# Fused two-model block, f32 on one core: GpSimd takes the low parts of four weight chunks in each attention, and spatial mixing runs in two parts

## The chip, the cores and the metric

One core of a Trainium2 chip runs the whole program. The metric is the device time of one execution in microseconds. The kernel before: median 2059.55 us of 3 runs (2058.70 to 2060.14).

## The reference

Two models run one after the other on 512 tokens of width 1024, in f32. The first is one hybrid layer (dilated attention, a gated linear recurrence, a merge). The second has two layers over x (512 tokens) and a context (256 tokens); the change lies in these. Each layer does:

```python
zx = split(modulate(rms_norm(x)) @ w_in, 10)         # a_val a_gate q k v u sv bg cg xin, 256 wide each
y_a = silu(layer_norm(depthwise_conv(a_val * sigmoid(a_gate)) + b))       # 31 taps
w   = softmax(q1 @ k1.T) - lam * softmax(q2 @ k2.T)                       # 4 heads, keys: context and x
y_b = rms_norm(w @ v) * (1 - lam_init)
s   = einsum('gpq,bcqgd->bcpgd', w_s, layer_norm(gelu(sv))) + b_s         # spatial mixing, chunks of 128
y_c = gelu(u) * s
y_d = bg * depthwise_conv(cg * xin)                                       # 3 taps
x  += gate * (concat(y_a, y_b, y_c, y_d) @ w_out)
x  += gate2 * (relu(modulate(rms_norm(x)) @ w1) ** 2 @ w2)
```

In layer 0 the context passes through the same steps; in layer 1 it only gives keys and values.

## The kernel before

**Products and weight chunks.** Every f32 product is made of three reduced-precision ones: high weight x high input, high weight x low input, low weight x high input. The weights come in chunks of 128 x 2048 (`wst`). For chunk n, SyncE loads `raw`, ScalarE copies it to `whi` (`split`, L2346, reduced precision), VectorE subtracts `wlo = raw - whi` (`split`, L2568, in place of `raw`), and TensorE waits for both counts, `w_hi` and `w_lo`, in `weights(n)`. Both counts go up by one per chunk, in order. There are three places for `raw`/`wlo`, two for `whi`; ScalarE can copy chunk n once TensorE is through with n-2, so high and low parts of n are made while TensorE works on n-1.

**Attention beside projections.** In each layer, chunks base to base+4 give the parts that attention and the long convolution need. Chunks base+5 to base+9 are worked in 80 k-steps (16 a chunk, 8 for each half c), and before each k-step g `fill(g)` puts in other TensorE work by a table (`Plan`, L161 on): `scores`, `turn` (transposes of the weights), `values` and `joined` of attention units, and the steps of the layer norm and of spatial mixing. Layer 0 has 20 units (5 a head), layer 1 has 16. The first three heads' units (`run(0, p.cut)`) start at k-step 6, the last head's (`run(p.cut, p.units)`) at 68 or 66. Between them lie `means` (k-step 53 or 45), `variances`, `spread` and spatial mixing (`s_mixed`, k-step 62 or 58).

**A unit v on three engines.** TensorE writes the scores of both softmaxes to PSUM (L689 to L692, L710). VectorE reduces their maxima (`maxima`, L1530, L1533), ScalarE takes exponentials into `prob` (L1083), VectorE combines both halves (`combine`: L1547, L1548, L1553), TensorE transposes the result (L721), ScalarE copies it to `ptd` (L1127), TensorE multiplies with v (L735), ScalarE copies pairs to `o_pair` (`kept`, L1099), TensorE transposes them (`joined`, L749), ScalarE scales them into `onat`. The scores of unit v+1 wait for the exponentials of unit v (one pair of PSUM tiles).

**What VectorE does in a unit**, in its order (`layer_dve`, `run`):

```python
combine(v)
if v + 1 < v1: maxima(v + 1, p.parts - 1)
splits = unit_weights(1 if two else 2)      # a due chunk's low part, whole (layer 0) or by halves
if v0 == 0: conv((1 if two else 0) if splits else 2)
if v in late: late[v]()
```

`conv` does steps of the 31-tap convolution (L1398), 62 in all; what is left after the units is done in one go before `means` (62 must be done by then). Chunks base+6 to base+9 come due in turn as ScalarE has evicted the chunk two before. base+9's low part is done between the two runs by `weights_due` in the norm's section, base+10's in the second run as `late[p.cut + 2]`.

**Spatial mixing.** `s_mixed` on TensorE waits for `snat` (`s_nat`) and for both products `yca * mixing` (`m_t`, L1630), since it overwrites that PSUM tile; then it does 48 (layer 1: 32) small matmuls (L793) into `mixing[l]` (c = 1) and `turned[l]` (c = 0). VectorE adds and multiplies (L1639, L1644), c = 1 first. The first scores after it wait for `sg_added`, since they overwrite the tile of c = 1 in layer 0; the first transposes overwrite that of c = 0.

**GpSimd** adds squares for the norms (L1973), makes low parts of the context's input (L1978) and issues a few loads; in attention, after `roped`, it issues the loads of `wsT` and `bsg` and then waits for the next norm's squares.

Of the kernel before, what the change touches and what calls it, by code (L numbers as in the profile page):

```python
# [72 lines left out]

BEHIND_NORM = (C_L + N_WIN + N_WOUT + 1, C_L + N_L + 1, C_L + N_L + N_WIN + N_WOUT + 1)
# [235 lines left out]
def build(nc, wst, mst, cbt, vec, xrs, xin, cin, gst, cst, msk, rop, row, sgw, sgb, out):  # L310
    with ExitStack() as ctx:
# [327 lines left out]
        def layer(pe, l, gemm, norm_sums, norm_spread, wait_high, wait_low, weights, step, half_gemm,  # L639
# [32 lines left out]
            def scores(v):  # L672
# [10 lines left out]
                if v == p.cut:  # L683
                    pe.wait_ge(sg_added, 2 * l + 1)
# [17 lines left out]
            def scores_part(v, i):  # L702


                h, j = v // p.per, v % p.per
                st = stack[h % 2]
                q, o = st[:, i, j * P:(j + 1) * P], parted[1][i]
                if i and v:
                    pe.wait_ge(q_e, p.part_done(v - 1, 1))
                pe.matmul(o[:, 0:T], q, st[:, 2 + i, 0:T], start=True, stop=True)  # L710
                pe.matmul(o[:, T:TX], q, st[:, 2 + i, T:TX], start=True, stop=True).then_inc(q_s, 1)

            def turn(v):
                pe.wait_ge(q_w, u0 + v + 1)
                pe.wait_ge(q_pt, u0 + v)
                if v == p.cut:
                    pe.wait_ge(sg_added, 2 * l + 2)
                for b in range(6 if v % p.per < 4 else 4):
                    if b == 4:
                        pe.wait_ge(q_on, u0 + v - p.second(v))  # L720
                    last = pe.transpose(turned[l][:, b * P:(b + 1) * P], prob[:, v % 2, 0, b * P:(b + 1) * P], ident)  # L721
                last.then_inc(q_t, 1)
# [62 lines left out]
            def s_mixed():  # L785
                pe.wait_ge(s_nat, l + 1)
                pe.wait_ge(m_t, 2 * l + 2)
                for c in (1, 0):
                    for j in range(nj):
                        for g in (2 * c, 2 * c + 1):  # L790
                            half = 64 * (g % 2)
                            o = (turned[l], mixing[l])[c][half:half + 64, j * P:(j + 1) * P]
                            last = pe.matmul(o, snat[:, j, 64 * g:64 * g + 64], wsT[:, g, :], start=True, stop=True)  # L793
                    last.then_inc(s_mix, 1)

            def fill(g):
# [19 lines left out]
                if g == p.mix:  # L816
                    s_mixed()
# [164 lines left out]
        def layer_act(act, l, split, split_quarter, norm_square, norm_root, norm_high, mod_shift, half_square, half_root,  # L982
# [156 lines left out]
            def run(v0, v1, late=None):  # L1139
# [5 lines left out]
                for v in range(v0, v1):  # L1145
                    if v + 1 < v1:
                        exp(v + 1, 0)
                    elif late:
                        late()
                    if v > v0:  # L1150
                        kept(v - 1)
                    if v + 1 < v1:
                        exp(v + 1, 1)
                    if v > v0:
                        scaled(v - 1)
                    if p.turned(v) < 80:
                        out(v)
                    weights_due()
# [185 lines left out]
        def layer_dve(dve, link, l, split, split_half, norm_inverse, norm_scale, modulate, modulation, coefficients,  # L1344
# [117 lines left out]
            def weights_due():  # L1462


                if due[0] is not None:
# [6 lines left out]
            def unit_weights(parts):  # L1472


                if due[0] is None:
                    return False
# [10 lines left out]
            def split_part(n, i):  # L1487
# [7 lines left out]
                if i:  # L1495
                    ins.then_inc(w_lo, 1)
                else:
                    link(ins)

# [134 lines left out]
            for i, (c, ps) in enumerate(((1, mixing[l]), (0, turned[l]))):  # L1634
                dve.wait_ge(s_mix, 2 * l + i + 1)
                if i:
# [9 lines left out]
                                         p.cut + 2: lambda: split(base + N_WIN), p.cut + 3: lambda: sub_norm(0)})  # L1646
# [319 lines left out]
        def _(pool):  # L1966
# [17 lines left out]

            pool.wait_ge(at_out, 16)
# [12 lines left out]
            for l in range(L2):  # L1998
# [7 lines left out]
                pool.dma_start(bsg[:], sgb[l]).then_inc(ld_sg, 16)  # L2006
                for k in range(1, KT - 1 if l == 0 else KT - 2):
# [997 lines left out]
```

## Time and profile before

| what | value |
|---|---|
| median of 3 runs | 2059.55 us |
| profiled execution, own time | 2057.66 us |
| its span | 2055.9 us |
| granted clock of TensorE, mean | 0.998 |
| TensorE busy | 2016.3 us (98%) |
| VectorE busy | 1273.5 us (62%) |
| ScalarE busy | 797.9 us (39%) |
| GpSimd busy | 72.4 us (4%) |
| low parts on VectorE (L2568) | 128 x 2.293 us |

PE is TensorE, DVE VectorE, ACT ScalarE, POOL GpSimd. In a row of a timeline the first number is the start in us from the span's start, the second the duration of the (merged) instructions; brackets give the engine's idle time before it and what ended it. Layer 0 of the second model runs its attention from about 698 to 862 us, layer 1 from about 1537 to 1656.

### The profile page before, as it was taken

The numbers are of one execution on the slowest core, as the hardware profiler recorded it, in microseconds if no ns is written. First come the engines' busy times: TensorE is split into PE (matmuls) and PEld (weight loads), VectorE is DVE, ScalarE is ACT, GpSimd is POOL, SyncE is SP. The second block draws the span as 40 slices with busy tenths as digits, with TensorE's granted clock in tenths as the row PEclk, the third lists the DMA queues.
The fourth block names the chain that finished last, engine by engine and source line by source line (L and its number), as shares of the span: only waits on it lengthen the run. The fifth ranks groups of instructions, "written<-read, shape, count | busy, mean of one in ns | idle before, by whom it ended". The sixth has DMA issues, their size and how long they took to land.

```text
span 2055.9 us, 26623 instructions
## 1 busy us (share of the span) xinstructions
PE 2016.3 (98%) x11176; PEld 1711.0 (83%) x11176; DVE 1273.5 (62%) x1720; ACT 797.9 (39%) x1140; POOL 72.4 (4%) x81
## 2 busy tenths in 40 slices
PE   7999999999999999999999999999999999999998
PEld 6989888778888988788888888888887788888887
DVE  8476866867747996737546455464699846344443
ACT  4433334494343465534113122132537634232231
POOL 0000000000030000030000000001100010000001
PEclk9999999999999999999999999999999999999999
DMA  9543523634421531223223233232354232322321
GB/s 327 204 158 124 205 103 128 194 114 166 176 101 64 172 103 72 73 95 113 103 103 123 93 116 110 103 123 92 121 167 111 73 111 84 103 85 100 103 97 67
DMA packets 55623, 250.76 MB, mean 122 GB/s; under 512 B 6512, under 2 KB 12800, under 8 KB 37328
## 3 DMA queue, kind: packets, MB, share of 16 engines
q1 hardware_dynamic: 53472, 244.38, 34.6%
q0 software_dynamic: 592, 2.46, 0.3%
q10 hardware_dynamic: 1440, 2.24, 0.3%
q8 instruction: 88, 1.44, 0.3%
q14 instruction: 31, 0.25, 0.0%
HBM read 232.00 MB, written 12.06 MB: 119 GB/s over the span
## 4 chain that ended last, share of the span: by engine, by line
PE 55%; DVE 4%; issue 1%; ACT 1%; DVEq 0%; ACTq 0%
PE banks L2185 52%; DVE small L1530 1%; DVE prob L1553 0%; DVE aconv L1398 0%; PE banks L669 0%; PE banks L668 0%; PE banks L667 0%; DVE small L1533 0%; PE banks L735 0%; PE banks L721 0%; DVE dconv L1514 0%; DVE hxl L2617 0%; DVE ntx L2612 0%; PE banks L710 0%; PE banks L2113 0%
## 5 line engine op out<-in xcount | busy, mean ns | idle before, releaser
L2185 PE MATMUL banks<-hxh,whi_f 128*128 128x512 f32 (+1 forms) x1464 | 581.4, 397 | 7.8 <-ACT hxh L2386 3.6
L2185 PE MATMUL banks<-hxh,wlo_f 128*128 128x512 f32 (+1 forms) x1464 | 570.7, 390 | 0.0
L2185 PE MATMUL banks<-hxl,whi_f 128*128 128x512 f32 (+1 forms) x1464 | 555.1, 388 | 0.2 <-DVE hxl L2647 0.2
L2568 DVE TENSOR_TENSOR wlo_f<-raw_f,whi_f 128x2048 fp32r<-128x2048 f32 x128 | 293.6, 2293 | 175.1 <-ACT whi_f L2346 174.8
L2346 ACT ACTIVATE whi_f<-raw_f 128x2048 fp32r<-128x2048 f32 x130 | 248.0, 1908 | 298.1 <-PE banks L2185 279.9
L2185 PEld LDWEIGHTS banks<-hxh,whi_f 128*128 128x128 f32 x1464 | 276.0, 189 | 78.2 <-issue 21.1
L2185 PEld LDWEIGHTS banks<-hxh,wlo_f 128*128 128x128 f32 x1464 | 275.8, 188 | 58.2
L2185 PEld LDWEIGHTS banks<-hxl,whi_f 128*128 128x128 f32 x1464 | 274.6, 188 | 54.9 <-DVE hxl L2647 0.9
L2185 PE MATMUL banks<-fxh,wlo_f 128*128 128x512 f32 (+1 forms) x528 | 205.3, 389 | 0.0
L2185 PE MATMUL banks<-fxh,whi_f 128*128 128x512 f32 (+1 forms) x528 | 204.3, 387 | 0.0
L2185 PE MATMUL banks<-fxl,whi_f 128*128 128x512 f32 (+1 forms) x528 | 203.4, 385 | 0.0
L1684 DVE SCALAR_TENSOR_TENSOR xT<-banks,small,xT 128x512 f32<-128x512 f32 x76 | 56.8, 750 | 235.2 <-PE banks L2185 235.2
L1298 ACT ACTIVATE relu<-banks 128x768 f32<-128x768 f32 (+1 forms) x64 | 45.1, 705 | 283.2 <-PE banks L2185 283.2
L1759 DVE TENSOR_TENSOR fsq<-relu 128x768 f32<-128x768 f32 (+1 forms) x64 | 52.8, 824 | 165.0 <-ACT relu L1298 165.0
L2185 PE MATMUL banks<-hch,whi_f 128*128 128x256 f32 x464 | 132.5, 286 | 0.6 <-ACT svn L1039 0.6
L2185 PE MATMUL banks<-hch,wlo_f 128*128 128x256 f32 x464 | 131.0, 282 | 0.0
L2185 PE MATMUL banks<-hcl,whi_f 128*128 128x256 f32 x464 | 130.4, 281 | 0.0
L2185 PEld LDWEIGHTS banks<-fxh,whi_f 128*128 128x128 f32 x528 | 99.3, 188 | 22.4
L2598 DVE SCALAR_TENSOR_TENSOR mvr<-mvr,c2b 128x1024 f32<-128x1024 f32 x96 | 117.2, 1220 | 0.0
L2185 PEld LDWEIGHTS banks<-fxl,whi_f 128*128 128x128 f32 x528 | 99.2, 188 | 21.2
L2185 PEld LDWEIGHTS banks<-fxh,wlo_f 128*128 128x128 f32 x528 | 99.3, 188 | 20.2
L1398 DVE SCALAR_TENSOR_TENSOR aconv<-gpad,vecs,aconv 128x798 f32<-128x798 f32 (+1 forms) x120 | 99.8, 894 | 0.0
(361 smaller groups left out, 3112.1 us busy)
## 6 DMA issues: line engine op xcount, KB each, us to landing
raw_f<-in_wst SPq DMA_DIRECT2D x133, 1024.0 KB, 4.9
mvr<-in_mst SPq DMA_DIRECT2D x120, 512.0 KB, 5.8
stack<-qk_parts SPq DMA_DIRECT2D x36, 192.0 KB, 6.8
x_kept<-xT SPq DMA_DIRECT2D x2, 2048.0 KB, 10.0
raw_f<-in_wst SPq DMA_DIRECT2D x8, 384.0 KB, 5.7
xT<-x_kept SPq DMA_DIRECT2D x2, 1536.0 KB, 8.8
qk_parts<-qk_h SPq DMA_DIRECT2D x3, 768.0 KB, 3.8
qk_parts<-qk_l SPq DMA_DIRECT2D x3, 768.0 KB, 3.6
```

Of the source, the lines that this page charges most:

```text
L1298: act.activation(relu[:, c, 0:wx], acc[:, c, 0:wx], ACT.Relu).then_inc(acc_free[c], 1)
L1398: ins = dve.scalar_tensor_tensor(aconv[:, c, 0:wc], gpad[:, c, tap:tap + wc], w, aconv[:, c, 0:wc], ALU.mult, ALU.add)
L1530: dve.tensor_reduce(dnm[:, z + part:z + part + 1], parted[l][part], AX_X, ALU.max, negate=True).then_inc(q_m, 1)
L1684: ins = dve.scalar_tensor_tensor(x_, acc[:, c, o:o + w], small[:, bass.ds(2 * t + g0, 1)], x_, ALU.mult, ALU.add)
L1759: dve.tensor_tensor(fsq[:, c, 0:wx], relu[:, c, 0:wx], relu[:, c, 0:wx], ALU.mult).then_inc(f_sq, 1)
L2185: last = pe.matmul(o, (wh, wl)[w][:, k, c, :], r[part][:, k, :], start=(k == order[0] and parts is not LOW and (w, part) == (0, 0)), stop= ...
L2346: act.activation(whi[n % 2 if n > N_FIRST else n][:], raw[w_place(n)][:], ACT.Copy).then_inc(w_hi, 1)
L2568: dve.tensor_tensor(wlo[r][:], raw[r][:], whi[n % 2 if n > N_FIRST else n][:].bitcast(F32), ALU.subtract).then_inc(w_lo, 1)
L2598: dve.scalar_tensor_tensor(w, w, 1.0, c2[:, 1], ALU.mult, ALU.mult, accum_out=mvc[:, col + 1:col + 2]).then_inc(mv_used, 1)
```

## The change

GpSimd makes the low parts of chunks base+6 to base+9 of both layers (`weights_low`), behind its loads for mixing; VectorE skips them (`GP_LOWS`) and so does two convolution steps in those units. VectorE waits for `w_lo` before it makes base+10's. `s_mixed` is two parts: c = 0 (into `turned[l]`) at k-step `p.mix` without the wait for `m_t`, c = 1 (into `mixing[l]`) at `p.mix + 1`; VectorE takes them in that order. The first scores of the last head wait for both adds in layer 0; in layer 1 only their second part does; the first transposes wait for the first add. In layer 0's second run ScalarE does `kept(v - 1)` before the next unit's exponentials.

```diff
@@ scores (TensorE)
-                if v == p.cut:
-                    pe.wait_ge(sg_added, 2 * l + 1)
+                if v == p.cut and l == 0:
+                    pe.wait_ge(sg_added, 2)
@@ scores_part (layer 1)
+                if i and v == p.cut:
+                    pe.wait_ge(sg_added, 2 * l + 2)
@@ turn
                 if v == p.cut:
-                    pe.wait_ge(sg_added, 2 * l + 2)
+                    pe.wait_ge(sg_added, 2 * l + 1)
@@ s_mixed
-            def s_mixed():
-                pe.wait_ge(s_nat, l + 1)
-                pe.wait_ge(m_t, 2 * l + 2)
-                for c in (1, 0):
-                    for j in range(nj):
...
-                    last.then_inc(s_mix, 1)
+            def s_mixed(c):
+                if c == 0:
+                    pe.wait_ge(s_nat, l + 1)
+                else:
+                    pe.wait_ge(m_t, 2 * l + 2)
+                for j in range(nj):
...
+                last.then_inc(s_mix, 1)
@@ fill
-                if g == p.mix:
-                    s_mixed()
+                if p.mix <= g <= p.mix + 1:
+                    s_mixed(g - p.mix)
@@ layer_act, run
+                    copied_first = two and v0 == p.cut and v > v0
+                    if copied_first:
+                        kept(v - 1)
                     if v + 1 < v1:
                         exp(v + 1, 0)
                     elif late:
                         late()
-                    if v > v0:
+                    if v > v0 and not copied_first:
                         kept(v - 1)
@@ layer_dve
             def weights_due():
-                if due[0] is not None:
+                if due[0] is not None and due[0] - base not in GP_LOWS:
...
             def unit_weights(parts):
-                if due[0] is None:
+                if due[0] is None or due[0] - base in GP_LOWS:
                     return False
...
+            def next_low(n):
+                dve.wait_ge(w_lo, n - N_FIRST)
+                split(n)
...
-            for i, (c, ps) in enumerate(((1, mixing[l]), (0, turned[l]))):
+            for i, (c, ps) in enumerate(((0, turned[l]), (1, mixing[l]))):
...
-                                         p.cut + 2: lambda: split(base + N_WIN), p.cut + 3: lambda: sub_norm(0)})
+                                         p.cut + 2: lambda: next_low(base + N_WIN), p.cut + 3: lambda: sub_norm(0)})
@@ gpsimd
+GP_LOWS = (6, 7, 8, 9)
+            def weights_low(n):
+                pool.wait_ge(w_hi, n + 1 - N_FIRST)
+                pool.wait_ge(w_lo, n - N_FIRST)
+                pool.tensor_tensor(wlo[n % W_RING][:], raw[n % W_RING][:], whi[n % 2][:].bitcast(F32), ALU.subtract
+                                   ).then_inc(w_lo, 1)
...
                 pool.dma_start(bsg[:], sgb[l]).then_inc(ld_sg, 16)
+                for j in GP_LOWS:
+                    weights_low(C_L + l * N_L + j)
```

## Rows read from the trace of the kernel before

**Rows 1.** the page, part 1: busy time, share of span and instructions of each engine

```profile
PE 2016.3 (98%) x11176; PEld 1711.0 (83%) x11176; DVE 1273.5 (62%) x1720; ACT 797.9 (39%) x1140; POOL 72.4 (4%) x81
```

**Rows 2.** busy time by stretch, both attentions: length, PE, PEld, DVE, ACT, POOL

```profile
698.00:862.00 164.00, 156.16 (x1135) 135.62 (x1135) 133.46 (x178) 100.41 (x220) 0.00 (x0) 1.00 0.29 87
1537.00:1656.00 119.00, 112.67 (x761) 90.62 (x761) 103.28 (x159) 83.55 (x158) 0.00 (x0) 1.00 0.35 105
```

**Rows 3.** waits of PE from 690 to 870 us: total, times, longest

```profile
PE banks L689 <- ACT prob L1083: 2.9, 6, 0.8
```

**Rows 4.** timeline of PE: start, duration, then idle before it and its releaser

```profile
807.43 2.84 PE L793 MATMUL banks<-wsT,snat 128*64 128x128 f32 x48 [1.79 <-DVE yca L1630]
834.01 0.33 PE L749 MATMUL banks<-consts,o_pair 128*128 128x128 f32 x1 [1.12 <-ACT o_pair L1099]
1600.02 1.96 PE L757 MATMUL banks<-aconv,consts 128*128 128x512 f32 x4 [0.60 <-DVE aconv L1398]
```

**Rows 5.** groups of instructions on POOL, shapes apart: busy, mean ns

```profile
L1973 POOL TENSOR_TENSOR nsq<-nsq 128x512 f32<-128x512 f32 x23 | 29.7, 1293 | 742.3 <-ACT nsq L2360 672.6 <-ACT nsq L2526 61.2 <-ACT nsq L1323 8.5
L1973 POOL TENSOR_TENSOR nsqm<-nsqm 128x256 f32<-128x256 f32 x6 | 4.4, 737 | 3.5 <-ACT nsqm L2360 3.5
```

**Rows 6.** timeline of DVE and POOL where the two overlap, outside attention

```profile
559.80 0.26 DVE L2668 TENSOR_TENSOR small<-mvc,vecs 128x96 f32<-128x96 f32 x1
1456.19 1.40 DVE L2668 TENSOR_TENSOR small<-mvc,vecs 128x96 f32<-128x96 f32 x1
1456.16 1.30 POOL L1973 TENSOR_TENSOR nsq<-nsq 128x512 f32<-128x512 f32 x1 [8.48 <-ACT nsq L1323]
1480.17 0.48 DVE L2612 SCALAR_TENSOR_TENSOR ntc<-cT,small,banks 128x256 f32<-128x256 f32 x1 [1.16 <-POOL hcl L1978]
1480.35 0.74 POOL L1978 TENSOR_TENSOR hcl<-ntc,hch 128x256 fp32r<-128x256 f32 x1 [0.21 <-ACT ntc L2389]
```

**Rows 7.** timeline of ACT: the high halves that four of the moved subtractions wait for

```profile
725.12 1.95 ACT L2346 ACTIVATE whi_f<-raw_f 128x2048 fp32r<-128x2048 f32 x1
759.46 1.91 ACT L2346 ACTIVATE whi_f<-raw_f 128x2048 fp32r<-128x2048 f32 x1
1560.86 1.92 ACT L2346 ACTIVATE whi_f<-raw_f 128x2048 fp32r<-128x2048 f32 x1
1584.03 1.90 ACT L2346 ACTIVATE whi_f<-raw_f 128x2048 fp32r<-128x2048 f32 x1
```

**Rows 8.** timeline of DVE at those places

```profile
727.54 2.00 DVE L1398 SCALAR_TENSOR_TENSOR aconv<-gpad,vecs,aconv 128x798 f32<-128x798 f32 x2
731.93 1.76 DVE L1533 TENSOR_REDUCE small<-banks 128x2 f32<-128x1536 f32 x1 [0.72 <-PE banks L692]
733.60 2.28 DVE L2568 TENSOR_TENSOR wlo_f<-raw_f,whi_f 128x2048 fp32r<-128x2048 f32 x1
759.67 1.76 DVE L1533 TENSOR_REDUCE small<-banks 128x2 f32<-128x1536 f32 x1 [0.90 <-PE banks L692]
1563.14 1.41 DVE L1398 SCALAR_TENSOR_TENSOR aconv<-gpad,vecs,aconv 128x512 f32<-128x512 f32 x2
1564.60 0.96 DVE L1530 TENSOR_REDUCE small<-banks 128x1 f32<-128x768 f32 x1
1587.51 0.96 DVE L1530 TENSOR_REDUCE small<-banks 128x1 f32<-128x768 f32 x1 [0.89 <-PE banks L711]
```

**Rows 9.** timeline of PE: transposes and scores that use DVE's results there

```profile
736.33 0.48 PE L689 MATMUL banks<-stack 128*128 128x512 f32 x1
1567.47 0.82 PE L721 MATMUL banks<-consts,prob 128*128 128x128 f32 x6
1592.21 0.82 PE L721 MATMUL banks<-consts,prob 128*128 128x128 f32 x6
```

**Rows 10.** lines L1083 (exponentials) and L1553 (combining), ns min/median/max

```profile
L1083 ACT ACTIVATE prob<-banks,small x64: 887/902/926, 701.0 to 1635.5; 128x768 f32<-128x768 f32 x64
L1553 DVE SCALAR_TENSOR_TENSOR prob<-prob,small x40: 476/1018/1021, 703.5 to 1638.0; 128x768 f32<-128x768 f32 x32, 128x256 f32<-128x256 f32 x8
```

More of the change, by code:

```diff
@@ L783, in spread @@
                 last.then_inc(m_bc, 1)
-            def s_mixed():
-                pe.wait_ge(s_nat, l + 1)
-                pe.wait_ge(m_t, 2 * l + 2)
-                for c in (1, 0):
-                    for j in range(nj):
[L790 to L793, printed above, removed]
-                    last.then_inc(s_mix, 1)
+            def s_mixed(c):
[4 more added lines that the diff above has]
+                for j in range(nj):
+                    for g in (2 * c, 2 * c + 1):
+                        half = 64 * (g % 2)
+                        o = (turned[l], mixing[l])[c][half:half + 64, j * P:(j + 1) * P]
+                        last = pe.matmul(o, snat[:, j, 64 * g:64 * g + 64], wsT[:, g, :], start=True, stop=True)
+                last.then_inc(s_mix, 1)
             def fill(g):
```

## Prediction, made blind

> **What bounds the kernel now.** I read the page first: TensorE is busy for 98% of the span [rows 1], so only its idle time can be won, and any delay that reaches it is paid in full. The edit touches the two stretches in which TensorE runs the attention units between k-steps of projections. There TensorE is idle for 164.00 - 156.16 = 7.8 us in the first layer and 119.00 - 112.67 = 6.3 us in the second [rows 2]. That 14.2 us is the ceiling of any gain. VectorE is busy for 133 of 164 and 103 of 119 us, GpSimd not at all [rows 2]. So VectorE is the second bound here: its order of reduce, combine and convolution paces the units.
>
> Next I read what TensorE waited for. In the first layer it waits 2.9 us in six pieces for the exponentials before scores (longest 0.8) [rows 3]; the two long ones follow units in which VectorE also did a weight subtraction. The single gaps are 1.79 us at the spatial mixing, 1.12 us for `o_pair`, and in the second layer 0.60 us for the last convolution [rows 4].
>
> **The parts.**
>
> *Relief on VectorE.* Eight subtractions of 2.28 us leave its queue. In the first layer a second convolution step (1.0 us) takes the place of each inside a unit, so 1.3 us per unit come free; worth about 1.5 us of the 2.9 us above, if nothing else changes. In the second layer each subtraction was cut in halves that stood in for two convolution steps of nearly the same length; what comes free is the tail of convolutions in front of the means: -0.6 [rows 4]. The last chunk of each layer was subtracted beside other waits of VectorE: 0.
>
> *Spatial mixing.* Half of the 48 matmuls (2.84 us in all) no longer waits for `yca`, so 1.4 us of work fills the 1.79 us gap, and the other half comes a k-step later when `yca` is there. VectorE takes each half as it comes: its two passes start earlier by about as much. -1.5 in the first layer. The second layer had no gap there: 0, plus a restart of some 0.1. Dropping the wait in front of the second layer's first scores: 0, since they did not wait.
>
> *`o_pair` before the next exponential.* It can remove up to 1.12 us, but the next scores wait for the same exponentials, and VectorE's subtraction of the output projection's first chunk stays in that unit: -0.3, with bounds -1.1 and +0.2. In the last unit the copy now stands ahead of the first `y_high`, which waits with it: within the same bounds.
>
> *GpSimd's own time.* The trace has no subtraction of 128x2048 there. Its adds take 737 ns for 256 columns and 1293 for 512 [rows 5], so 2.17 ns a column and, for 2048, 1.29 + 1536 x 0.00217 = 4.6 us, double VectorE's. It starts when ScalarE has the high half, and the chunk is needed a whole chunk later (ready at 1585.93 + 4.6 = 1590.5, needed after 1600.02): no lateness of weights. GpSimd's queue holds nothing else between the loads for mixing and the norm's adds after attention. No DMA is added or moved; the loads still wait for TensorE's chunk alone. VectorE's new wait, in front of the output projection's chunk, is for a count that GpSimd reaches with the chunk TensorE is already working on: 0.
>
> *What GpSimd does to VectorE.* This decides. A VectorE operation of 96 columns takes 0.26 us alone; with a GpSimd add that began 0.03 us before it, it took 1.40 us and ended 0.13 us after that add's end [rows 6]. Both its inputs lie in SBUF. A VectorE operation with one input in PSUM ran beside a GpSimd subtraction in its usual 0.48 us [rows 6]. So while GpSimd runs, VectorE's operations on two SBUF tensors stand still, for the whole of GpSimd's instruction. In the units that is the convolution and the combining; the reduces read PSUM. Eight holds of 4.6 us lie in a stretch where VectorE is nearly always busy, and what is blocked heads a queue with the next reduce behind it.
>
> The Trainium skill (GPSIMD Engine Reference, Specifications) says contention arises with VectorE instructions in a 2-port mode "or with two SBUF inputs". Its Advanced Engine Details (VectorE Performance Modes) names "2p Vector instructions" alone, a mode that the skill's VectorE page denies to `tensor_tensor`; by that narrower note none of this would block, and the sum would be that of rival 1. The 1.40 us row speaks for the first.
>
> Now each hold, starting as ScalarE's high half ends [rows 7]:
>
> - First layer, second moved chunk: hold 727.1 to 731.7. The convolutions that started at 727.54 [rows 8] end at 733.7 instead; combining (1.02 us and two small operations, 1.3) ends at 735.1, and the reduce of 731.93 starts there: +3.2. The scores at 736.33 [rows 9] need that reduce (1.76) and two exponentials of 0.90 [rows 10]: 738.7, +2.4. The subtraction at 733.60 is gone, which gives back its wait: net **+1.8**.
> - First layer, third: high half ready at 761.37, VectorE's reduce ends at 761.43: a race. If GpSimd gets in after one convolution, as above without the head start: +3.0. If only at the next reduce, it costs nothing, the relief stays: -0.6. The trace shows no contest against back-to-back VectorE operations. I take **+1.5**.
> - Second layer, second: hold 1562.9 to 1567.4. Convolutions of 1563.14 end at 1568.8, the reduce of 1564.60 starts there (+4.2), combining ends at 1571.0, the transposes of 1567.47 slip by 3.5, and the next scores a little more: **+3.9**.
> - Second layer, third: GpSimd gets in at 1586.6, behind the running convolutions. The reduce of 1587.51 is free, its combining ends at 1592.6 or, if GpSimd came between the convolutions, 1593.8; the transposes at 1592.21 slip by 0.5 to 1.7 and the last unit's by more, 2.5 to 3.4: **+2.2**.
> - The other four: the first chunk's hold in either layer ends about when the first combining becomes due (VectorE waits there for the first exponentials), the fourth's in the first layer falls in an idle stretch, in the second on one `ug` product. Between 0 and 1 each; together **+0.9**.
>
> Sum: 1.8 + 1.5 + 3.9 + 2.2 + 0.9 - 0.6 - 1.5 - 0.3 = **+7.9 us**. The 1.5 of relief is inside the first two items. Against the profiled execution (2057.66 us, span 2055.9) that is 2065.6; the median of the runs, 2059.55, lies 1.9 above it, so the forecast in its terms is **2067.5 us**. With the first layer's race lost and the upper ends throughout it is some +13 (2072.5); with TensorE's slack absorbing half of the holds, +3.5 (2063).
>
> **Rivals.**
>
> 1. *No blocking.* GpSimd's subtraction runs beside VectorE's work, and only the savings stand: -1.5 (relief) -0.6 -1.8 (mixing, gap closed) -0.7 (`o_pair`) = -4.6, 2055.0. For it: VectorE is second bound and loses 18 us of work. Against it: the 1.40 us row. It decides if hold times of convolutions beside GpSimd stay at 1.0 us. Chance 0.16.
> 2. *Blocking, but cancelled.* VectorE keeps its turn through back-to-back operations, GpSimd gets in at the reduces, and the slack between combining and transposing swallows the rest (1588.5 + 1.3 = 1589.8 against 1592.21 is 2.4 us, 1566.9 against 1567.47 is 0.6 [rows 8, 9]); losses of some 4.5 meet savings of 4.5: 2059.5, within 0.2%. For it: the third item's lower branch. Against: the holds are longer than either slack. Chance 0.12.
> 3. *Weights late.* GpSimd, stalled in turn by VectorE, delivers a chunk after TensorE wants it; it would have to lose over 9 us for that. Chance 0.02, 2075.
>
> **Numbers.** The forecast, blocked convolutions, has 0.70; its own range is 2063 to 2072.5. The whole range has to reach past rival 2 towards rival 1: 2055.5 to 2072.5. 0.2% is 4.1 us, about what a measurement can tell from no change. Faster by more: rival 1 mostly, 0.15. Within: rival 2 and the forecast's low end, 0.15. Slower: 0.70.
>
> **What the new profile would show.** GpSimd: eight subtractions of 4.4 to 4.8 us. VectorE: in the units of chunks 7 and 8, a convolution or combining of 3 to 5 us in place of 1.0. TensorE: new waits of 2 to 4 us for `prob` at the transposes or for exponentials near 738 and 1568, no gap at 807, none at 1600. The forecast is wrong if those VectorE operations keep their 1.0 us, or if they stretch and TensorE's idle time in the two stretches does not grow.

## The result: 0.6% slower, and the profile after

The changed kernel takes 2072.57 us (median of 16 runs, 2061.92 to 2076.59), the kernel before, run beside it, 2060.57 us (16 runs, 2057.86 to 2062.51). The ratio is 1.006, with a 95% interval of 1.0045 to 1.0074: 12 us slower. Forecast were 2067.5 us and slower with a chance of 0.70; the measured time lies 5.1 us above that and just outside the range (2072.5). In most kernels of this case some executions lie some ten us below the rest (4 of these 16; of the kernel before none of the 16 here, and 18 of the 87 that ran beside the experiments); the medians below leave them in. The profiled execution took 2072.57 us, with a span of 2070.8 us and a mean granted clock of 0.995 (before 2057.66, 2055.9, 0.998).

The page after, part 1, beside [rows 1]:

```profile
PE 2021.7 (98%) x11176; PEld 1714.1 (83%) x11176; DVE 1272.3 (61%) x1710; ACT 797.8 (39%) x1140; POOL 110.4 (5%) x89
```

GpSimd has eight instructions and 38 us more. VectorE has ten instructions fewer, yet loses only 1.2 us where eight subtractions of 2.29 us should have saved 18.3: its other instructions together became 17 us longer. TensorE executes the same matmuls and is busy 5.4 us longer.

Busy time by stretch after, the two attentions of [rows 2] and then three short stretches (columns as there; the third number from the right is the granted clock):

```profile
698.00:870.00 172.00, 161.01 (x1139) 139.08 (x1138) 133.92 (x175) 101.10 (x220) 19.15 (x4) 0.97 0.28 83
1545.00:1671.00 126.00, 115.13 (x760) 91.63 (x761) 101.81 (x153) 83.47 (x158) 18.87 (x4) 0.99 0.33 99
740.00:744.00 4.00, 4.00 (x15) 3.43 (x15) 3.51 (x4) 1.93 (x4) 0.00 (x0) 0.57 0.00 0
775.00:779.00 4.00, 2.83 (x9) 2.08 (x8) 3.68 (x6) 2.76 (x6) 0.00 (x0) 0.50 0.02 4
1580.00:1583.00 3.00, 3.00 (x9) 2.42 (x9) 2.93 (x6) 2.50 (x5) 0.00 (x0) 0.50 0.00 0
```

The stretches are 8 and 7 us longer. TensorE is idle in them for 11.0 and 10.9 us, against 7.8 and 6.3. And where the clock stood at 1.00 in both before, it is at half, 1.2 instead of 2.4 GHz, in three short stretches (3.4, 6.8 and 3.4 us long).

Timeline of VectorE and GpSimd after, at the places of [rows 8]:

```profile
727.74 4.58 POOL L2005 TENSOR_TENSOR wlo_f<-raw_f,whi_f 128x2048 fp32r<-128x2048 f32 x1 [23.66 <-ACT whi_f L2371]
728.13 6.00 DVE L1407 SCALAR_TENSOR_TENSOR aconv<-gpad,vecs,aconv 128x798 f32<-128x798 f32 x2
765.26 6.36 DVE L1407 SCALAR_TENSOR_TENSOR aconv<-gpad,vecs,aconv 128x798 f32<-128x798 f32 x2
765.36 5.41 POOL L2005 TENSOR_TENSOR wlo_f<-raw_f,whi_f 128x2048 fp32r<-128x2048 f32 x1 [33.04 <-ACT whi_f L2371]
1570.97 4.60 POOL L2005 TENSOR_TENSOR wlo_f<-raw_f,whi_f 128x2048 fp32r<-128x2048 f32 x1 [19.34 <-ACT whi_f L2371]
1571.26 5.52 DVE L1407 SCALAR_TENSOR_TENSOR aconv<-gpad,vecs,aconv 128x512 f32<-128x512 f32 x2
1599.25 5.07 POOL L2005 TENSOR_TENSOR wlo_f<-raw_f,whi_f 128x2048 fp32r<-128x2048 f32 x1 [23.68 <-ACT whi_f L2371]
1600.76 0.96 DVE L1545 TENSOR_REDUCE small<-banks 128x1 f32<-128x768 f32 x1 [0.89 <-PE banks L714]
1601.63 0.15 DVE L1562 RECIPROCAL small<-small 128x2 f32<-128x2 f32 x1
1601.82 2.51 DVE L1563 SCALAR_TENSOR_TENSOR small<-small 128x1 f32<-128x1 f32 x1
```

Two convolution steps took 2.00 and 1.41 us before; beside GpSimd's subtraction they take 6.00 and 5.52. If both steps run after the hold, it ended at 734.13 - 2.00 = 732.13 and at 1576.78 - 1.41 = 1575.37, that is 4.4 us after GpSimd's start both times: nearly the whole of its 4.6. At 765.36 GpSimd came behind the first of two steps issued back to back, was recorded 0.8 us longer, and got in before the second: the race that the prediction left open was lost. Beside the last subtraction shown, a reduce that reads PSUM takes its usual 0.96 us ([rows 8]), a reciprocal with one input passes in 0.15 us, and the one-element operation with two inputs right behind it takes 2.51 us (0.22 at other places). An operation with one input in PSUM and one in SBUF, at 1627.18 beside the subtraction that started at 1626.89, took 0.69 us as it does without one. These rows carry more than the 0.48 us row of [rows 6], which had begun 0.18 us ahead of GpSimd's instruction.

Timeline of TensorE after, its gaps, with ScalarE's row in front of the first:

```profile
738.99 0.52 ACT L1116 ACTIVATE onat<-banks,small 128x64 f32<-128x64 f32 x2
739.55 0.44 PE L724 MATMUL banks<-consts,prob 128*128 128x128 f32 x2 [2.61 <-ACT onat L1116]
773.06 0.87 PE L724 MATMUL banks<-consts,prob 128*128 128x128 f32 x6 [2.02 <-DVE prob L1568]
776.63 0.79 PE L690 MATMUL banks<-stack 128*128 128x512 f32 x1 [1.17 <-ACT prob L1089]
1579.09 0.89 PE L724 MATMUL banks<-consts,prob 128*128 128x128 f32 x6 [3.34 <-DVE prob L1568]
1607.75 0.44 PE L724 MATMUL banks<-consts,prob 128*128 128x128 f32 x2 [1.64 <-ACT onat L1124]
```

These are transposes and scores that stand behind a held VectorE. In two of the rows the combination itself goes straight to TensorE (`prob`). In the first it goes the longer way round: four of a unit's six transposes ran at 736.34, the other two wait in `turn` for `onat`, and ScalarE made `onat` (738.99 to 739.51) only behind the exponentials (from 737.22), which waited for the reduce that VectorE ended at 737.18, behind the held convolution and the combination. The row of 1.64 us is of the same kind. The gaps of 1.79 and 1.12 us of [rows 4] are gone from their places. The half-clock stretches lie right behind the gaps of 2.61, 2.02 and 3.34 us.

### The profile page after: what moved, and what is told of

Same layout as the page of the kernel before. It is cut to its first block, busy times and chain, and to the rows that moved or that the text cites. A ratio compares the mean times of both kernels' runs of the same rounds, so it can differ in the third digit from the quotient of the medians.

```text
span 2070.8 us, 26629 instructions
## 1 busy us (share of the span) xinstructions
PE 2021.7 (98%) x11176; PEld 1714.1 (83%) x11176; DVE 1272.3 (61%) x1710; ACT 797.8 (39%) x1140; POOL 110.4 (5%) x89
## 4 chain that ended last, share of the span: by engine, by line
PE 88%; DVE 7%; ACT 2%; issue 2%; DMA 1%; POOL 0%; DVEq 0%; SPq 0%; ACTq 0%; POOLq 0%
PE banks L2210 73%; PE banks L2234 1%; PE banks L2235 1%; PE banks L2236 1%; DVE aconv L1407 1%; PE banks L593 1%; DMA mvr<-in_mst 1%; DVE small L1548 1%; PE banks L738 1%; PE banks L668 1%; PE banks L669 1%; PE banks L670 1%; DVE small L1545 1%; DVE prob L1568 1%; PE banks L573 1%
## 5 line engine op out<-in xcount | busy, mean ns | idle before, releaser
L2593 DVE TENSOR_TENSOR wlo_f<-raw_f,whi_f 128x2048 fp32r<-128x2048 f32 x122 | 279.9, 2294 | 174.2 <-ACT whi_f L2371 174.0
L1407 DVE SCALAR_TENSOR_TENSOR aconv<-gpad,vecs,aconv 128x798 f32<-128x798 f32 (+1 forms) x120 | 112.5, 999 | 0.0
```

The lines of the kernel that those rows point to most:

```text
L1407: ins = dve.scalar_tensor_tensor(aconv[:, c, 0:wc], gpad[:, c, tap:tap + wc], w, aconv[:, c, 0:wc], ALU.mult, ALU.add)
L2593: dve.tensor_tensor(wlo[r][:], raw[r][:], whi[n % 2 if n > N_FIRST else n][:].bitcast(F32), ALU.subtract).then_inc(w_lo, 1)
```

## The experiments

Four theories were put on record (a variant of A came with e6). **A**: a GpSimd subtraction keeps out VectorE's operations with two SBUF inputs, TensorE starves, and its clock falls behind the long gaps. **B**: the new order of spatial mixing costs the time. **C**: each subtraction on GpSimd costs alike, wherever it falls. **D**: the clock falls through GpSimd's added work, not through the gaps.

All results in one table. "Idle" is the length of the stretch less TensorE's busy time in it, in the profiled execution, from 690 to 880 us (before: to 871) and from 1530 to 1690. The last two columns are means over the executions that make up the upper group: the span times the mean granted clock (what the span would be at 2.4 GHz throughout, if TensorE was busy in the slow stretches), and the rest of the span. The clock has three decimals, so one execution gives them to 1 us. Each ratio is to the executions of the kernel before that ran beside that version: 16 with a median of 2060.57 for the whole change, the 28 of the first row for e1, e2, e3 and e7, 31 (2059.43) for e4, e5, e6 and e6b, another 28 (2059.63) for e8, e9 and e10.

| kernel | median us (runs) | ratio, 95% interval | idle, layer 0 / 1 | span x clock | rest |
|---|---|---|---|---|---|
| before | 2060.09 (28) | | 8.22 / 6.68 | 2052.2 | 6.3 |
| whole change | 2072.57 (16) | 1.006 (1.0045 to 1.0074) | 11.74 / 11.24 | 2061.3 | 10.5 |
| e1 mixing only | 2059.86 (12) | 0.9993 (0.9976 to 1.001) | 7.11 / 6.65 | 2052.7 | 5.9 |
| e2 subtractions only | 2073.09 (9) | 1.0065 (1.0045 to 1.0085) | 12.28 / 11.20 | 2062.3 | 9.6 |
| e3 chunks 6, 9 | 2060.53 (12) | 1.0007 (0.9996 to 1.0017) | 7.29 / 6.82 | 2053.7 | 5.1 |
| e4 chunk 7 | 2065.9 (10) | 1.0039 (1.0016 to 1.0062) | 8.91 / 9.41 | 2057.6 | 6.5 |
| e5 chunk 8 | 2066.28 (10) | 1.0045 (1.0027 to 1.0064) | 9.96 / 7.70 | 2054.9 | 9.1 |
| e6 4 pieces | 2069.4 (10) | 1.006 (1.0041 to 1.008) | 11.34 / 9.89 | 2059.9 | 7.6 |
| e6b 16 pieces | 2061.03 (10) | 1.0011 (0.9992 to 1.003) | 6.76 / 7.81 | 2054.5 | 4.3 |
| e7 VectorE late, 2 reduces | 2084.52 (4) | 1.0123 (1.01 to 1.0146) | 14.73 / 13.68 | 2065.4 | 17.2 |
| e8 7, 8 in 16 pieces | 2060.38 (12) | 1.001 (0.9991 to 1.0028) | 6.34 / 6.78 | 2053.6 | 5.2 |
| e9 VectorE late, 1 reduce | 2067.49 (9) | 1.0041 (1.0021 to 1.0062) | 11.29 / 10.38 | 2061.8 | 4.4 |
| e10 one input on GpSimd | 2067.84 (10) | 1.005 (1.0032 to 1.0068) | 10.12 / 9.25 | 2059.4 | 6.2 |

Not all of the rest is a loss. In each of the 13 profiles the last 5 to 7 us of the span run at half clock, when TensorE has next to nothing left to do; that is 2 to 4 us of every figure in the last column, and it cancels between kernels to about 1 us. The end of the changed kernel:

```profile
2067.00:2070.80 3.80, 0.00 (x0) 0.00 (x0) 0.47 (x2) 0.00 (x0) 0.00 (x0) 0.50 0.78 263
```

### Which part of the change: e1, e2, e3

e1 is the changed kernel with the subtractions back on VectorE. e2 is the kernel before with the four subtractions on GpSimd (and VectorE's wait for them), without the new order of mixing and `o_pair`. e3 leaves two of the four to GpSimd.

```diff
-GP_LOWS = (6, 7, 8, 9)
+GP_LOWS = ()          # e1
+GP_LOWS = (6, 9)      # e3
```

> The change without GpSimd's part: VectorE makes all low parts, spatial mixing in two parts and the earlier o_pair stay. Theory A (GpSimd's subtraction shuts out VectorE's operations on two SBUF tensors; TensorE then starves and its clock falls): TensorE's gap of 1.79 us at the mixing is gone, no clock dip in the attention, 2058.5 us against 2060.6 of before (-1 to -2.5). Theory B (the new order of mixing and waits costs the time): most of the 12 us stay, 2068 us or more.

> The kernel before with GpSimd's part alone (four low parts per layer), spatial mixing and o_pair as before. Theory A: the whole loss and without the gains of the mixing, 2074 us (2069 to 2078 by how often the clock falls), convolution steps of 5 to 6 us in the trace. Theory B: within 2 us of before, 2060.

> The change with GpSimd taking chunks base+6 and base+9 alone; VectorE takes +7 and +8. Theory A: these two meet VectorE while it waits or reads PSUM; delays of 0.2 to 0.6 us at the first combining of each layer, no long gap of TensorE, no clock dip: 2059 us, within 1 us of the change without GpSimd. Theory C (each GpSimd subtraction costs alike, half the number costs half): 2058.5 + 7 = 2065.5 us.

e2 alone has the whole loss, e1 none: B is out. Chunks 6 and 9, half of the subtractions, cost nothing that can be measured: C is out as well. In e3 they add 0.2 us of idle time in each layer to e1's. That no clock dip would come in e1 and e3 was a miss, as the next rows show.

e1 also shows what the mixing order brings. The 1.79 us gap is gone and the idle time of layer 0 is 1.1 us less, but the ratio doesn't tell it from nothing, where 1 to 2.5 us less had been expected: the step behind now waits longer (TensorE waits 1.21 us for `hcl` where it waited 0.52). And in the profiled execution the clock fell where TensorE had no gap above 0.2 us, during the variances. Busy time of one stretch of e1:

```profile
802.00:808.00 6.00, 6.00 (x26) 5.52 (x24) 1.94 (x4) 3.12 (x12) 0.00 (x0) 0.50 0.00 0
```

The profiles of e3, e5 and e10 have half clock at the same place (802 to 810), those of the other seven versions with the new order don't, nor do before and e2, which have the old one. Whether the new order makes it more frequent is not shown; in the mean e1's rest (5.9 us) is no larger than before's (6.3). Other short stretches at half clock come and go outside attention, as at 1460 to 1464 in the profile of before and at 601 to 604 in e1, e3 and e7.

### Chunk by chunk: e4 and e5

```diff
+GP_LOWS = (7,)        # e4
+GP_LOWS = (8,)        # e5
```

> Of the four subtractions only chunk 7's is left to GpSimd; the other three are VectorE's again, the mixing order is the new one. Theory A (GpSimd's subtraction keeps out the VectorE operation that wants two inputs, TensorE starves, its clock falls behind the gap): the doubled convolution row near 728 stays at 5.5 to 6.3 us (2.00 before) and the one near 1571 at 5.0 to 5.8 us (1.41 before); TensorE's gap of 2.6 us near 740 and of 3.3 us near 1579 both stay, that of 2.0 us near 773 is gone. TensorE's idle time is 1.8 + 3.3 = 5 us over the kernel with no subtraction on GpSimd, and half-clock stretches behind the two gaps add 2 to 5 us: 2065 to 2069.5. Theory C (each of the four costs alike, whatever VectorE is doing): a quarter of 12.5 us, 2062 to 2064. Theory that only the clock counts and not the gap: as before, 2060.

> Only chunk 8's subtraction is left to GpSimd. Theory A: the doubled convolution row near 765 is long (5.5 to 6.4 us) if GpSimd gets in between the two back-to-back steps again, and TensorE's gap near 773 is about 2 us with one of 1.2 us behind it; in layer 1 the combining near 1602 waits 2 us and TensorE's gap near 1608 is 1.6 us; the gaps near 740 and 1579 are gone. Idle time over the kernel with no subtraction on GpSimd: (2.0 + 1.2 - 0.85) + (1.6 - 0.6) = 3.4 us, with one half-clock stretch behind the gap near 773 (2 to 3.5 us): 2063 to 2067, less than with chunk 7 alone. Theory C: 2062 to 2064, the same as with chunk 7 alone.

Timeline of TensorE in e4 at its two long gaps:

```profile
740.95 0.44 PE L724 MATMUL banks<-consts,prob 128*128 128x128 f32 x2 [2.61 <-ACT onat L1116]
1574.29 0.95 PE L724 MATMUL banks<-consts,prob 128*128 128x128 f32 x5 [3.35 <-DVE prob L1568]
```

and busy time of two stretches behind them:

```profile
741.00:745.00 4.00, 4.00 (x16) 3.40 (x17) 3.80 (x4) 1.82 (x4) 0.00 (x0) 0.61 0.00 0
1575.00:1578.00 3.00, 3.00 (x11) 2.51 (x10) 2.93 (x7) 2.36 (x4) 0.00 (x0) 0.50 0.00 0
```

Both gaps and both half-clock stretches are those of the whole change. Timeline of TensorE in e5:

```profile
770.63 0.87 PE L724 MATMUL banks<-consts,prob 128*128 128x128 f32 x6 [2.03 <-DVE prob L1568]
774.21 0.50 PE L690 MATMUL banks<-stack 128*128 128x512 f32 x1 [1.66 <-ACT prob L1089]
```

Again the gap of the whole change, but here the matmul behind it runs at its usual pace (0.50 us where it is 0.79 in the changed kernel): a gap of 2.03 us with half clock behind it in one kernel and without in another. Against e1, chunk 7 adds 1.80 and 2.76 us of idle time, chunk 8 adds 2.85 and 1.05, chunks 6 and 9 add 0.35 together: 8.8 us. The whole change has 9.2 more than e1, and in span times clock 8.6 more; the idle terms add up. Both medians came within the expected ranges, but the expectation that chunk 8 costs less than chunk 7 was a miss: they are equal in the median. In e5's column of the rest stand 9.1 us, in e4's 6.5, though e4's profile shows two half-clock stretches behind its gaps and e5's none behind its own. What e5's profile does have is half clock at e1's place, and at 1466 to 1469, ahead of attention:

```profile
803.00:810.00 7.00, 7.00 (x30) 6.44 (x31) 2.35 (x5) 3.51 (x14) 0.00 (x0) 0.53 0.00 0
```

What the clock costs doesn't add up chunk by chunk.

### The hold taken apart: e6, e6b, e8

GpSimd subtracts each chunk in 4 pieces of 512 columns (e6) or 16 of 128 (e6b). Each piece waits on a semaphore for the one before, so the pieces are not issued back to back. e8 does so in 16 pieces for chunks 7 and 8 alone.

```diff
-                pool.tensor_tensor(wlo[n % W_RING][:], raw[n % W_RING][:], ...
+                for i in range(4):                    # e6b: 16
+                    f = slice(WF // 4 * i, WF // 4 * i + WF // 4)
+                    if i:
+                        gp_count[0] += 1
+                        pool.wait_ge(lru_sp, 1 + gp_count[0])
+                    pool.tensor_tensor(wlo[n % W_RING][:, f], raw[n % W_RING][:, f], ...
```

> The whole change, but GpSimd subtracts each chunk in four pieces of 512 columns, one by one. Theory A (the two engines keep each other out for one instruction at a time): a piece is 1.1 to 1.3 us, and a VectorE operation with two inputs that arrives during one starts behind it instead of behind 4.6 us. Chunk 7's two convolution steps then take 3.0 to 4.5 us together instead of 6.0, TensorE's gaps near 740 and 1579 shrink to 1 to 1.8 us, and there is no half-clock stretch behind them: 2061 to 2067. GpSimd's span for a chunk grows to 5 to 8 us, since VectorE's operations now come in between. Theory A' (GpSimd keeps the access until its queue is empty, or wins every time against a waiting VectorE): the rows are as with one instruction and the time is 2071 to 2075. Theory C: more instructions, so the same or slower than 2072.5.

> As with four pieces, but sixteen of 128 columns. Theory A: a piece is 0.3 to 0.5 us and a VectorE operation waits for at most one of them, again and again: each of VectorE's two-input operations in the stretch is 0.1 to 0.4 us longer, some ten of them per subtraction. TensorE's gaps near 740, 773 and 1579 are at most 1.5 us; 2060 to 2066, at or under the four pieces. The subtractions take 7 to 12 us each; if one becomes late, TensorE waits for its weights and the time is over 2070 with a gap in front of a projection step. Theory A': as the change, 2071 to 2075 or slower.

> The whole change, but chunks 7 and 8 are subtracted in sixteen pieces of 128 columns each and chunks 6 and 9, which cost nothing measurable, in one instruction. Theory A (one instruction at a time, TensorE starves behind a long one): no row of two convolution steps is over 2.6 us in the two stretches, no gap of TensorE there over 1.3 us, no half-clock stretch there; 2057 to 2061, so as before or a little faster, since VectorE is rid of four subtractions and nothing waits for it. Rival (the many short instructions keep VectorE's steps long, and what it is rid of is given back in waits): 2060 to 2063, as the sixteen pieces of all four.

Timeline of GpSimd and VectorE in e6, then in e6b, at chunk 7 of layer 0:

```profile
728.88 6.61 POOL L2012 TENSOR_TENSOR wlo_f<-raw_f,whi_f 128x512 fp32r<-128x512 f32 x4 [23.64 <-ACT whi_f L2378]
729.26 3.73 DVE L1407 SCALAR_TENSOR_TENSOR aconv<-gpad,vecs,aconv 128x798 f32<-128x798 f32 x2
733.10 1.06 DVE L1563 SCALAR_TENSOR_TENSOR small<-small 128x1 f32<-128x1 f32 x1
734.20 2.10 DVE L1568 SCALAR_TENSOR_TENSOR prob<-prob,small 128x768 f32<-128x768 f32 x1
```

```profile
729.17 12.34 POOL L2012 TENSOR_TENSOR wlo_f<-raw_f,whi_f 128x128 fp32r<-128x128 f32 x16 [18.31 <-ACT whi_f L2378]
729.55 2.21 DVE L1407 SCALAR_TENSOR_TENSOR aconv<-gpad,vecs,aconv 128x798 f32<-128x798 f32 x2
732.20 1.23 DVE L1568 SCALAR_TENSOR_TENSOR prob<-prob,small 128x768 f32<-128x768 f32 x1
```

With 4 pieces the two convolution steps take 3.73 us, but now the combination is held too (1.06 + 2.10 us, 1.24 without a hold): (3.73 - 2.00) + (1.06 - 0.22) + (2.10 - 1.02) = 3.65 us late in place of 4.0. The engines take turns here, so four holds of a piece (1.29 us in the median) delay the unit nearly as much as one long one. This was a miss: TensorE's gaps shrink only to 2.27 and 2.11 us, each with half clock behind it in the profile, against the 1 to 1.8 expected, and the median is over the expected 2067. The ratio, 1.006, is even that of the whole change; the kernel before had a median of 2059.43 beside the one and 2060.57 beside the other. With 16 pieces the convolution steps take 2.21 us and the combination 1.23; GpSimd needs 12.3 us for this chunk instead of 4.6 (13.7 for the longest), and its weights are still in time. No gap of TensorE in the two stretches is over 1.21 us, and the loss is gone: 2061.03 and, with chunks 6 and 9 whole, 2060.38. The same columns on the same engine cost 12 us or nothing, by the length of one instruction: this carries A. A' is out for pieces with a wait between them; pieces issued back to back were not run.

Neither version beats the kernel before, though; e8's time fits A's range and its rival's alike. e8's profile shows what VectorE's relief is worth. Waits of TensorE from 690 to 870 us in e8, its largest:

```profile
PE banks L690 <- ACT prob L1089: 1.8, 5, 0.7
PE banks L2218 <- DVE hcl L1675: 1.2, 1, 1.2
```

The waits for exponentials fall from 2.9 [rows 3] to 1.8 us, the mixing's gap of 1.79 is gone, `hcl` takes 0.7 us back, and the rest is below what the runs can tell.

### The clock: e7 and e9

No subtraction on GpSimd; VectorE makes extra reduces of 2048 columns in the units of chunks 7 and 8 (two in e7, one in e9), so that its results come late while GpSimd is idle. Their results go nowhere. The profiles have 8 and 4 of these reduces, 2.28 us each: two or one for each of the two chunks in each layer.

```diff
+                    late_unit = due[0] is not None and due[0] - base in (7, 8) and not fresh[0] and not half[0]
...
+                    if late_unit:
+                        for _ in range(2):            # e9: 1
+                            link(dve.tensor_reduce(spare, c2b[:].rearrange("p a b -> p (a b)"), AX_X, ALU.max))
```

> The change without GpSimd's part, and instead VectorE does two further reduces over 2048 columns (results unused, some 2.2 us each) in the units where chunks +7 and +8 come due: VectorE is late by 4.4 us for another reason, GpSimd idle. Theory A: TensorE waits 2 to 4 us at each of the four places and its clock shows half speed for some us behind the long ones, as with GpSimd: 2058.5 + 8 idle + 3 to 6 of clock, 2068 to 2073 us. Rival D (the clock falls because GpSimd's work is added, not because TensorE stands): the waits are there, but the clock stays at full speed: 2066 us.

> No subtraction on GpSimd; VectorE makes one extra reduce of 2048 columns (some 2.2 us, result unused) in each unit of the stretches of chunks 7 and 8 instead of two. If a half-clock stretch comes behind every TensorE gap that VectorE's lateness makes, however short, it comes here too and the time lies half way between 2060 and 2084.5, at 2072. If it takes a gap as long as those of 2.0 to 4.3 us that had one behind them, gaps are 1.3 to 1.8 us here, none of them has a half-clock stretch behind it, and the idle time of 4 to 6 us stands alone: 2064 to 2068, with a clock of 0.997.

Timeline of TensorE in e7, then busy time of the stretch behind each of the four gaps:

```profile
746.60 0.66 PE L725 MATMUL banks<-consts,prob 128*128 128x128 f32 x4 [3.54 <-DVE prob L1569]
781.04 0.87 PE L725 MATMUL banks<-consts,prob 128*128 128x128 f32 x6 [3.62 <-DVE prob L1569]
1591.82 0.47 PE L753 MATMUL banks<-consts,o_pair 128*128 128x128 f32 x1 [3.60 <-ACT o_pair L1106]
1620.00 0.90 PE L725 MATMUL banks<-consts,prob 128*128 128x128 f32 x3 [4.32 <-DVE prob L1569]
```

```profile
748.00:752.00 4.00, 2.84 (x9) 2.10 (x8) 3.67 (x7) 3.06 (x6) 0.00 (x0) 0.50 0.00 0
784.00:788.00 4.00, 3.39 (x10) 2.67 (x10) 3.68 (x6) 1.75 (x4) 0.00 (x0) 0.50 0.02 4
1592.00:1596.00 4.00, 4.00 (x15) 3.41 (x16) 3.65 (x6) 1.86 (x5) 0.00 (x0) 0.50 0.02 4
1620.00:1624.00 4.00, 4.00 (x12) 3.00 (x12) 4.00 (x6) 0.81 (x1) 0.00 (x0) 0.50 0.00 0
```

Every one of the four gaps has its half-clock stretch, and GpSimd does nothing there (its column is 0.00): D is out. The size was a miss, though: 2084.52 us against the 2068 to 2073 expected. Against e1 the idle time is 14.7 us more, not 8, and the rest 11.3 us more, not 3 to 6: each gap is 3.5 us or longer, and the half clock at each lasted 6.8 us (in layer 1 it began within the gap). Timeline of TensorE in e9 at the first delay, and the clock around it and around the longest gap there (2.00 us, ending at 1600.85):

```profile
740.74 0.88 PE L725 MATMUL banks<-consts,prob 128*128 128x128 f32 x6 [1.23 <-DVE prob L1569]
744.32 0.50 PE L691 MATMUL banks<-stack 128*128 128x512 f32 x1 [1.66 <-ACT prob L1090]
```

```profile
740.00:748.00 8.00, 5.60 (x47) 4.61 (x48) 7.91 (x9) 3.59 (x7) 0.00 (x0) 1.00 0.00 0
1600.00:1608.00 8.00, 6.05 (x45) 4.48 (x46) 7.23 (x10) 3.44 (x8) 0.00 (x0) 1.00 0.00 0
```

The same kind of delay, half as long, costs idle time alone (7.9 us over e1, where 4 to 6 had been expected; the median is within the expected 2064 to 2068): e9's span times clock is 9.6 us over before, as much as the whole change's 9.1, and its rest is 4.4 us, under before's 6.3. Its median is 5.1 us below that of the whole change, and the upper groups of the two don't overlap (2065.4 to 2069.7 against 2071.0 to 2076.6). Over the profiled executions of these kernels, all ten gaps of 2.6 us or more in the two stretches had half clock right behind them; of seven from 2.0 to 2.4 us four had it; right behind the shorter ones there was none.

### What GpSimd's instruction must be: e10

In place of the subtraction GpSimd writes `raw` times zero, so these chunks' low parts are zero.

```diff
-                pool.tensor_tensor(wlo[n % W_RING][:], raw[n % W_RING][:], whi[n % 2][:].bitcast(F32), ALU.subtract
+                pool.tensor_scalar(wlo[n % W_RING][:], raw[n % W_RING][:], 0.0, None, ALU.mult
```

> In place of the four subtractions GpSimd writes the first input times zero, an operation with one input over the same 2048 columns (so the low part of these four chunks is zero in the products). If only a GpSimd operation with two inputs keeps VectorE's two-input operations out, the rows of two convolution steps near 728 and 765 are back at 2.0 us and the one near 1571 at 1.4 us, however long GpSimd works beside them, and the time is that of the kernel without them, 2058 to 2061. If any long GpSimd operation on this memory keeps them out, the rows grow by what is left of GpSimd's instruction (3 to 4 us if it lasts 4.5 us), and the time is 2070 to 2074.

Timeline of GpSimd and VectorE in e10:

```profile
727.54 5.37 POOL L2005 TENSOR_SCALAR wlo_f<-raw_f 128x2048 fp32r<-128x2048 f32 x1 [22.56 <-ACT whi_f L2371]
727.93 5.06 DVE L1407 SCALAR_TENSOR_TENSOR aconv<-gpad,vecs,aconv 128x798 f32<-128x798 f32 x2
1568.57 5.37 POOL L2005 TENSOR_SCALAR wlo_f<-raw_f 128x2048 fp32r<-128x2048 f32 x1 [18.44 <-ACT whi_f L2371]
1568.83 4.58 DVE L1407 SCALAR_TENSOR_TENSOR aconv<-gpad,vecs,aconv 128x512 f32<-128x512 f32 x2
```

A GpSimd operation with one input holds VectorE as well (it still writes SBUF; one that only writes was not run). The hold ends at 732.99 - 2.00 = 730.99 and at 1573.41 - 1.41 = 1572.00, 3.4 us after GpSimd's start, though GpSimd's row says 5.37. What VectorE loses is in VectorE's row; why GpSimd's is longer is open. A hold shorter by 1 us makes gaps of 1.67 and 2.40 us in place of 2.61 and 3.34, with no half clock behind them; the median of 2067.84 is under the expected 2070 to 2074, which had taken the hold for 4.5 us and the clock with it.

The Trainium skill (SBUF — State Buffer, Who interferes with whom) says that a VectorE instruction with two SBUF inputs contends with a GpSimd instruction that reads SBUF, and that whichever has the shared ports keeps them for its whole instruction. The rows of the subtraction agree: 4.4 of 4.6 us held, the reciprocal with one input let through in 0.15 us. In e10 one GpSimd input is enough, but the hold is shorter than the recorded instruction, 3.4 of 5.37 us.

## Why the prediction was right in its mechanism and too low

**The hold** was as foreseen: the held operations are those with two SBUF inputs, and they stand still for nearly all of GpSimd's instruction (4.4 of 4.6 us). Its length (4.6 us, from [rows 5]) and the places (near 738, 773 and the transposes of the second layer) came as the prediction put them. Rival 1 (no blocking) fell with the 6.00 and 5.52 us rows, rival 2 (blocking, cancelled) with the 6.36 us row, where VectorE did not keep its turn, and with the idle time; rival 3 never showed, not even with GpSimd at 13.7 us a chunk. The ground for it was thin: one row of 96 columns, and one row for PSUM that had a head start. One place came by another path: near 738 the prediction had the scores wait for the exponentials, and it was `onat` behind them that TensorE waited for.

**The idle time**, term by term, as the experiments give it: layer 0, second chunk +1.8 forecast, +1.80 measured (e4). Third chunk +1.5, as a mean of a race between +3.0 and -0.6: lost, +2.85 (e5). Layer 1, second +3.9, and the gap came as 3.35; third +2.2, the gap came as 1.65 (e5). The convolution tail's -0.6 came as well: its gap of 0.60 at 1600.02 [rows 4] is gone in e4, in e5 and in the whole change. It can be gained only once, so layer 1 grows by 2.76 and 1.05 in e4 and e5, and by 4.56 in the whole change. In e8 it is gone too, with TensorE not late, so relief of VectorE is enough to close it, but there other waits took it back (layer 1 idles 6.78 us against 6.68). The other four +0.9, measured +0.35 (e3). Mixing and `o_pair` -1.8, measured -1.1 (e1): part came back as a longer wait for `hcl`. The forecast sum was +7.9; the change in idle time in the two stretches is 3.5 + 4.6 = +8.1, and in span times clock 9.1. That the sum is so near is in part luck: the lost race and the smaller gain of mixing (+2.1 together) stand against shorter gaps in layer 1 and the cheap chunks 6 and 9 (-1.7).

**What failed** is the step ahead of the sum: that "any delay that reaches it is paid in full", that is, once. It has no term for TensorE's clock. The rest of the span (the share of half clock) grew from 6.3 us (executions beside e1; those beside the whole change have no clock on record) to 10.5 us in the mean, 4.2 us, and in the profiled executions from 2055.9 x 0.002 = 4 to 2070.8 x 0.005 = 10; the three stretches behind the gaps, 13.6 us long together, are at most 6.8 of it. With it, 7.9 + 4.2 = 12.1, near the 12.0 by which the medians differ (the means of the upper groups differ by 9.1 + 4.2 = 13.3). The last 1.0 of the 5.1 us over the forecast is no step of the prediction: the kernel before took 2060.57 us beside the change, and the forecast was built on 2059.55. As a difference, 12.0 is inside the prediction's own upper end of +13; as a time it is 0.07 us outside, and the range had room for it only with every idle term at its upper end. The prediction had looked at the clock only as the 1.00 in [rows 2], and no row of before has a gap over 1.79 us in these stretches, so it had no price for one.

That long gaps (3.5 us and more) bring half clock without GpSimd is shown by e7; that a shorter delay of the same kind spares it, by e9; and in e10 GpSimd works at least as long as in the change, TensorE's gaps are 1.67 and 2.40 us, and the clock behind them stays. For the change's own gaps of 2.6 to 3.3 us, which were not made without GpSimd, the same cause is the plain reading, not a separate proof. Open is what decides for gaps between 2.0 and 2.4 us, and why e4 and e5 differ in the mean rest of the span (6.5 and 9.1 us) against what their profiled gaps suggest. Open is also the group of executions ten us lower, which the kernel before and seven of the twelve other versions showed and none of the profiled executions belongs to.

## What to carry to other kernels

Before work is moved to GpSimd, look at what VectorE does at that time: here its operations with two SBUF inputs stopped for nearly the whole of a GpSimd subtraction (4.4 of 4.6 us), while those that read PSUM or have one input went on. If it must be moved, cut it into pieces much shorter than the slack behind VectorE (a median of 0.46 us each did here, 1.29 us did not), and expect only the relief that the waits of the bounding engine show. In a kernel bound by TensorE price a stall twice: its length, and the clock behind it if the gap is longer than any that the trace has at full clock.

## What was not expected of the hardware

- A waiting GpSimd instruction gets in between two VectorE operations issued back to back (5.41 us at 765.36), and with four pieces, a semaphore wait between them, the convolution steps and the combination are each held again (3.73, 1.06 and 2.10 us in e6).
- TensorE at half clock for 3.4 to 6.8 us behind gaps of 2.0 to 4.3 us, and also without a gap (802 to 808 us in e1).
- GpSimd's recorded time can be longer than its hold: 5.37 us recorded, 3.4 us held in e10.
- 128 pieces of 128 columns take 462 ns on GpSimd in the median and 621 in the mean (some wait for VectorE), so sixteen take 9.2 to 13.7 us where one instruction takes 4.6.
